# A decoder layer on one core: the scan's levels ahead of the weight splits, its table transfers later, and one unit moved behind the branch's output

## The chip, the cores and the metric

One core of a Trainium2 chip runs the whole kernel. The metric is the device time of the core in microseconds, lower is better. The kernel before has a median of 922.0 us in three runs (921.9 to 927.62).

## The reference

One layer of a hybrid decoder for 512 prompt tokens and 64 sample tokens (8 sequences of 8), all in float32. Tokens are normalised, projected by one wide matrix into queries, keys, values, the input u of a state-space branch and two gates; an attention branch and the state-space branch are merged with sigmoid gates; then come an output projection, a squared-ReLU MLP and a per-layer embedding.

```
h = rms_norm(x, g_mix);  proj = h @ w_in        # q, k, v, u, gate_a, gate_s
o = attend(rms_norm(q), rms_norm(k), v, sb_bias)
y_ssm, h_last = s5_branch(u, h0, ...)           # complex diagonal scan over time, 32 groups of 64 states
ssm_out = (gelu(y_ssm) @ w_glu_val) * sigmoid(gelu(y_ssm) @ w_glu_gate)
x = x + (sigmoid(gate_a) * (o @ w_attn_out) + sigmoid(gate_s) * ssm_out) @ w_out
x = x + square(relu(rms_norm(x, g_mlp) @ w_up)) @ w_down
x = x + (p @ w_ple) * sigmoid(rms_norm(x, g_ple) @ w_ple_gate)
```

The state-space branch is computed by chunks of 8 time steps: S = the state that each of the 64 prompt chunks adds, a scan over the chunks in six doubling levels, and y = (a table of responses) x u + (a table CA of output powers) x (state before the chunk).

## The kernel before, in words

Every dense product is cut into units: a block of weights of 1024 columns times all 576 tokens. A weight block is loaded by SyncE into one of five raw buffers (wraw), rounded by ScalarE to a high part (whi, line 1361) and completed by VectorE to a low part (wlo, line 1774, the helper `lower`), in one of three split buffers (NSPLIT, line 54). TensorE then makes three products a block (high x high, high x low, low x high), 48 matmuls a unit, into one of two PSUM slots that alternate (`dense_job`, line 137); it waits for wlo and until the slot's last result but one has been read.

The order of all work is one hand-written list of events in `schedule_of`. Each engine walks the same list and does its own part of each event, in that order; nothing overtakes on an engine. `unit()` (line 161) first calls `flush()` (line 146), which puts the splits that have become possible (a unit's buffers are free once the unit three earlier is consumed) into the list, then the unit. So the split of unit n+2 stands right ahead of unit n. `begin(k)` flushes too and issues a first part of the next unit's products, to stand ahead of something that TensorE might have to wait for.

The stretch around the change runs these units of `w_in` (numbers are places in the list of units): 12 to 19, gate blocks 8 to 15; 20 to 23, the values v; 24 to 27, gate blocks 0 to 3. ScalarE evicts a gate unit into one of two staging buffers gst (line 1442), and GpSimd stores it to DRAM (`gates_spill`, line 1276, one DMA on GpSimd's queue, semaphore `gate_out`). Ahead of the eviction of gate turn t (unit 12 is turn 0) ScalarE waits until the store of turn t-2 has landed (line 1440). GpSimd issues that store only when its own walk of the list comes to the unit.

Beside the units run the parts of the scan:

- `scan` level 0 to 5 on VectorE (line 2097): two products into sc, then three additions into the states Hb (helper line 1750). After level 5 `final` makes the last states. In the loop at line 316, a call of `flush()` stands ahead of each level from 1 on.
- `vs` (ScalarE) copies the response table out of PSUM; `vd` (GpSimd, line 1208) makes a diagonal dti, adds it to vs and stores vs to DRAM (vs_spill); `tload` (GpSimd, line 1230) waits until that store has landed and issues eight DMAs that lay it out as the table Tm.
- `swap_out`/`swap_in` (GpSimd, line 1237): two DMAs that send half of a pair of tables to DRAM, a wait until both have landed, and two DMAs that bring them back into the other half of the partitions. `tables` does this for CA, `states` for the scanned Hb (it first waits for the scan). All of them are counted on two semaphores, vs_spilled and t_in.
- `y` 0 to 3 (TensorE, two banks each; it waits at y 0 for all twelve of t_in's DMAs), with a gelu on ScalarE and a store `y_spill` on GpSimd (line 1255), and `sfinal`, the last states.
- `vout` 0 to 4 turns v to token order. ScalarE's first copy of it (line 1596) waits until all four y_spill stores have landed. vout 4 reuses the bank of vout 0.

```
for lvl in range(6):          # before
    if lvl:
        flush()
    event("scan", lvl)
    ...
    unit()
```

Of the kernel before, what the change touches and what calls it, by code (L numbers as in the profile page):

```python
# [124 lines left out]
def schedule_of(units):  # L125
# [7 lines left out]
    def job(name, place):  # L133
        jobs[name] = (place, uses[place])
        uses[place] += 1

    def dense_job(name):
        job(name, only[0] if only else DENSE + dense[0] % 2)
        dense[0] += 1

    def event(*name, place=None):
        ev.append(name)
        if place is not None:
            job(name if len(name) > 1 else name[0], place)

    def flush():
        while pending:
            event(*pending.pop(0))

    def consumed(name):  # L150

        used.add(name)
        while ahead[0] < len(tasks):
            task = tasks[ahead[0]]
            slots = [place[task] + s for s in range(2 if task[0] == "split" else 1)]
            if any(user.get(s - 2 * NSPLIT) not in used | {None} for s in slots):
                break
            pending.append(task)
            ahead[0] += 1

    def unit(k=1, split_first=True):
        for _ in range(k):
            if split_first:
                flush()
            event("unit", n[0])
            consumed(("split", n[0]))
            for j in range(units[n[0]][3]):
                dense_job(("m", n[0], j))
            n[0] += 1
# [36 lines left out]
    def begin(k1):  # L206

        flush()
        event("part", n[0], begun.get(n[0], 0), k1)
        begun[n[0]] = k1  # L210
# [103 lines left out]
            event("s", i, part, place=2 * (i % 2) + part)  # L314
    event("tzero")
    for lvl in range(6):
        if lvl:
            flush()
        event("scan", lvl)
        if lvl == 5:  # L320
            event("final")
        unit()
        if lvl == 0:
            for t in range(5):
                event("kout", t, place=t % 4)
        if lvl == 1:
            for odd in range(2):
                event("vs", odd, place=odd)
            event("swap_out", "tables")
        if lvl == 2:  # L330
            event("swap_in", "tables")
            event("vd")
        if lvl == 3:
            event("tload")
        if lvl in (3, 4):
            unit()
    event("swap_out", "states")
    event("swap_in", "states")
    unit()
    unit()  # L340
    begin(4)
    for q in range(4):
        for side in range(2):
            event("y", q, side, place=2 * (q % 2) + side)
        if q % 2 == 0:
            unit()
        elif q == 1:
            begin(4)
            event("pairqk", 0)
    event("sfinal", place=0)  # L350
    for t in range(5):
        event("vout", t, place=t % 4)
    only.append(DENSE)
# [218 lines left out]
def build(nc, i, o):  # L572

    units = units_of()
    schedule, jobs = schedule_of(units)
    ctx = ExitStack()
    with ctx:

        def semaphore(name):
            return ctx.enter_context(nc.semaphore(name))  # L580
# [30 lines left out]
        vs_spilled = semaphore("vs_spilled")  # L611
# [350 lines left out]
        def full(job):  # L962

            return full_of(job), jobs[job][1] + 1
# [131 lines left out]
        def _(pool):  # L1096
# [85 lines left out]
            for e in schedule:  # L1182
                k, a = e[0], e[1:]
# [46 lines left out]
                elif k == "tload":  # L1230

                    pool.wait_ge(tm_zero, 1)
                    pool.wait_ge(vs_spilled, 16 * 3)
                    for n in range(CH):
                        pool.dma_start(Tm[GC * n:GC * n + GC, :, GC * n:P],
                                      vs_d[:, :, 0:P - GC * n]).then_inc(t_in, 16)
                elif k in ("swap_out", "swap_in"):
# [5 lines left out]
                    if k == "swap_out":  # L1243
                        if a[0] == "tables":
                            for odd in range(2):
                                pool.wait_ge(*full(("vs", odd)))
                        else:
                            pool.wait_ge(scanned, 7)
                        pool.dma_start(memory[0], part_im[0:NS]).then_inc(vs_spilled, 16)
                        pool.dma_start(memory[1], part_re[NS:P]).then_inc(vs_spilled, 16)  # L1250
                    else:
                        pool.wait_ge(vs_spilled, 16 * (2 if a[0] == "tables" else 5))
                        pool.dma_start(part_re[NS:P], memory[0]).then_inc(t_in, 16)
                        pool.dma_start(part_im[0:NS], memory[1]).then_inc(t_in, 16)
                elif k == "y" and a[1] == 1:
                    q = a[0]
# [489 lines left out]
        def _(vector):  # L1746
# [147 lines left out]
            for e in schedule:  # L1894
                k, a = e[0], e[1:]
# [201 lines left out]
                elif k == "scan":  # L2097

                    lvl = a[0]
# [15 lines left out]
                elif k == "final":  # L2115
# [10 lines left out]
                    tt(Fh[:, 0], Fh[:, 0], t9[1][:, 1], ALU.subtract).then_inc(count.up(dve_steps), 1)  # L2126
                    tt(Fh[:, 1], Fh[:, 1], t9[1][:, 0], ALU.add).then_inc(count.up(dve_steps), 1)
                    vector.wait_ge(*count.last)
                    vector.wait_ge(vs_spilled, 16 * 3)
                    nc.vector.tensor_copy(Fo[:].rearrange("q i (n p) -> q i p n", p=GP), Fh[:]).then_inc(  # L2130
                        count.up(fo_ready), 1)
                elif k == "pairqk":
# [97 lines left out]
                elif k == "ysplit":  # L2230
                    q = a[0]
# [40 lines left out]
                elif k == "prod":  # L2272

                    q, j = pairs.index(a[0]), a[1]
# [611 lines left out]
```

## Time and profile before

| | value |
|---|---|
| runs | 927.62, 921.9, 922.0 us; median 922.0 |
| the profiled execution | 927.62 us, span in the trace 925.9 us |
| TensorE busy | 906.0 us (98%) |
| VectorE, ScalarE, GpSimd busy | 603.8, 443.2, 97.0 us |
| DMA | 105.7 MB, mean 114 GB/s |

Times in the trace count from the start of the span, in us. A timeline row gives start, duration, engine, line, operation, what is written and read, how many instructions are merged, and in brackets the idle time of the engine just before with the work that ended it. PE is TensorE, DVE VectorE, ACT ScalarE, POOL GpSimd. PEclk is the clock granted to TensorE as a share of 2.4 GHz. For a DMA, the time to landing counts from its issue.

### The profile page before, as it was taken

The numbers are of one execution on the slowest core, as the hardware profiler recorded it, in microseconds if no ns is written. First come the engines' busy times: TensorE is split into PE (matmuls) and PEld (weight loads), VectorE is DVE, ScalarE is ACT, GpSimd is POOL, SyncE is SP. The second block draws the span as 40 slices with busy tenths as digits, with TensorE's granted clock in tenths as the row PEclk, the third lists the DMA queues.
The fourth block names the chain that finished last, engine by engine and source line by source line (L and its number), as shares of the span: only waits on it lengthen the run. The fifth ranks groups of instructions, "written<-read, shape, count | busy, mean of one in ns | idle before, by whom it ended". The sixth has DMA issues, their size and how long they took to land.

```text
span 925.9 us, 17543 instructions
## 1 busy us (share of the span) xinstructions
PE 906.0 (98%) x7350; PEld 882.5 (95%) x7350; DVE 603.8 (65%) x815; ACT 443.2 (48%) x663; POOL 97.0 (10%) x151
## 2 busy tenths in 40 slices
PE   6999999998999999999999999999999999999998
PEld 5999998998999889999999999999999999999998
DVE  6689699810777746474568666666676666778453
ACT  7446333233876544544356544444444444446532
POOL 5390036102001210100000000000000000000000
PEclk9999999999999999999999999999999999999999
DMA  8521579844423576522323322223323223242202
GB/s 229 131 83 45 155 214 189 198 117 131 124 72 100 194 274 217 171 69 71 90 69 92 92 88 83 86 88 91 92 76 94 84 91 91 92 137 71 70 4 99
DMA packets 135333, 105.71 MB, mean 114 GB/s; under 512 B 18688, under 2 KB 124536, under 8 KB 134968
## 3 DMA queue, kind: packets, MB, share of 16 engines
q1 hardware_dynamic: 129096, 83.38, 30.6%
q0 software_dynamic: 6064, 21.19, 8.0%
q8 instruction: 58, 0.95, 0.4%
q14 instruction: 19, 0.16, 0.1%
q10 hardware_dynamic: 96, 0.04, 0.0%
HBM read 90.48 MB, written 13.98 MB: 113 GB/s over the span
## 4 chain that ended last, share of the span: by engine, by line
PE 88%; DVE 6%; ACT 3%; issue 1%; DMA 1%; SPq 0%; ACTq 0%; DVEq 0%; POOLq 0%
PE dense L2324 62%; PE banks L2324 19%; PE scoreA L2324 3%; PE banks L2511 2%; DVE Hb L1750 1%; DVE sc L1750 1%; DMA xtok<-in_x_prompt 1%; PE scoreB L2324 1%; ACT whi L1361 1%; DVE wlo L1774 1%; DVE Llo L1774 1%; ACT t L1655 1%; DVE t L2148 1%; DMA y_spill<-ygelu 0%; DVE Ssum L1750 0%
## 5 line engine op out<-in xcount | busy, mean ns | idle before, releaser
L1774 DVE TENSOR_TENSOR wlo<-wraw,whi 128x1024 fp32r<-128x1024 f32 (+2 forms) x139 | 152.7, 1103 | 108.9 <-ACT whi L1361 96.9
L2324 PE MATMUL dense<-hid,whi 128*128 128x256 f32 (+1 forms) x1024 | 176.5, 294 | 0.1
L2324 PE MATMUL dense<-act_hi,whi 128*128 128x256 f32 (+1 forms) x736 | 168.5, 300 | 2.5 <-DVE wlo L1774 2.2
L2324 PE MATMUL dense<-act_hi,wlo 128*128 128x256 f32 (+1 forms) x736 | 164.5, 295 | 0.0
L2324 PE MATMUL dense<-act_lo,whi 128*128 128x256 f32 (+1 forms) x736 | 164.3, 295 | 0.0
L2324 PEld LDWEIGHTS dense<-hid,whi 128*128 128x128 f32 x1024 | 152.3, 187 | 0.5 <-issue 0.5
L1361 ACT CAST whi<-wraw 128x1024 fp32r<-128x1024 f32 x100 | 109.9, 1101 | 45.6 <-PE banks L2324 44.1
L2324 PEld LDWEIGHTS dense<-act_hi,whi 128*128 128x128 f32 x736 | 125.0, 190 | 5.7 <-DVE wlo L1774 2.4
L2324 PEld LDWEIGHTS dense<-act_lo,whi 128*128 128x128 f32 x736 | 125.3, 189 | 0.0
L2324 PEld LDWEIGHTS dense<-act_hi,wlo 128*128 128x128 f32 x736 | 125.1, 189 | 0.0
L2324 PE MATMUL dense<-hid,wlo 128*128 128x256 f32 (+1 forms) x512 | 108.8, 293 | 0.0
L2324 PEld LDWEIGHTS dense<-hid,wlo 128*128 128x128 f32 x512 | 85.3, 187 | 0.0
L2324 PE MATMUL banks<-XT,whi 128*128 128x288 f32 x416 | 83.7, 294 | 0.0
L1377 ACT CAST whi<-wsum 128x512 fp32r<-128x512 f32 x52 | 32.3, 621 | 86.2 <-PE dense L2324 63.5
L1855 DVE TENSOR_TENSOR R<-R,dense 128x576 f32<-128x576 f32 x64 | 48.0, 750 | 34.7 <-PE dense L2324 34.6
L2324 PEld LDWEIGHTS banks<-XT,whi 128*128 128x128 f32 x416 | 66.4, 188 | 0.0
L2324 PE MATMUL banks<-XT,wlo 128*128 128x288 f32 x208 | 61.3, 295 | 0.0
L1154 POOL DMA_DIRECT2D ptok<-in_p_prompt x4 | 2.2, 546 | 445.0 <-PE banks L2324 433.1
L2324 PE MATMUL dense<-yh,whi 128*128 128x256 f32 (+1 forms) x256 | 47.9, 300 | 0.6 <-ACT sg L1452 0.3
L2324 PE MATMUL banks<-act_hi,wlo 128*128 128x288 f32 x156 | 45.9, 294 | 0.0
L2324 PE MATMUL banks<-act_lo,whi 128*128 128x288 f32 x156 | 45.9, 294 | 0.0
L2324 PE MATMUL banks<-act_hi,whi 128*128 128x288 f32 x156 | 45.8, 294 | 0.0
(375 smaller groups left out, 1592.9 us busy)
## 6 DMA issues: line engine op xcount, KB each, us to landing
wraw<-in_w_in SPq DMA_DIRECT2D x32, 512.0 KB, 5.7
wraw<-in_w_up SPq DMA_DIRECT2D x32, 512.0 KB, 4.1
wraw<-in_w_down SPq DMA_DIRECT2D x32, 512.0 KB, 4.2
gates_spill<-gst POOLq DMA_DIRECT2D x16, 288.0 KB, 3.3
page<-in_cache_k SPq DMA_DIRECT2D x16, 256.0 KB, 8.7
page<-in_cache_v SPq DMA_DIRECT2D x16, 256.0 KB, 7.3
wraw<-in_w_out SPq DMA_DIRECT2D x8, 512.0 KB, 4.1
wraw<-in_w_ple_gate SPq DMA_DIRECT2D x8, 512.0 KB, 4.1
```

Source lines behind the costliest of these rows:

```text
L1154: pool.dma_start(ptok[0:n, t % 2, :], src).then_inc(x2_in[t % 2], 16)
L1361: nc.scalar.copy(by_channel(u, whi[:, wslot(u), :]), by_group(u, wraw[:, u % NRAW, :])).then_inc(count.up(w_hi), 1)
L1377: nc.scalar.copy(wblock(whi, u, j), src).then_inc(count.up(w_hi), 1)
L1655: nc.scalar.activation(t1[h % 2][:], zflat(h), ACT.Exp, bias=bias[:, h:h + 1]).then_inc(count.up(z_free), 1)
L1750: return nc.vector.tensor_tensor(out=out, in0=in0, in1=in1, op=op)
L1774: return nc.vector.tensor_tensor(out=lo, in0=whole, in1=f32(hi), op=ALU.subtract)
L1855: nc.vector.tensor_tensor(out=R[:, m % 8, :], in0=R[:, m % 8, :], in1=prod(job), op=ALU.add).then_inc(count.upto(*read(job)), 1)
L2148: nc.vector.scalar_tensor_tensor(out=t2[h % 2][:], in0=zflat(h), scalar=bias[:, h:h + 1], in1=t1[h % 2][:], op0=ALU.add, op1=ALU.max).then ...
L2324: return nc.tensor.matmul(out, lhsT, rhs, start=start, stop=stop, skip_group_check=True)
L2511: return nc.tensor.transpose(out, in_, ident[0:rows, 0:rows])
```

## The change

The change edits the list of events, and three counts that follow from it.

```diff
@@ -314,8 +314,6 @@
     event("tzero")
     for lvl in range(6):
-        if lvl:
-            flush()
         event("scan", lvl)
         if lvl == 5:
             event("final")
@@ -326,17 +324,15 @@
         if lvl == 1:
             for odd in range(2):
                 event("vs", odd, place=odd)
+        if lvl == 3:
+            event("vd")
+            event("tload")
             event("swap_out", "tables")
-        if lvl == 2:
             event("swap_in", "tables")
-            event("vd")
-        if lvl == 3:
-            event("tload")
         if lvl in (3, 4):
             unit()
     event("swap_out", "states")
     event("swap_in", "states")
-    unit()
     unit()
     begin(4)
     for q in range(4):
@@ -344,10 +340,12 @@
             event("y", q, side, place=2 * (q % 2) + side)
         if q % 2 == 0:
             unit()
-        elif q == 1:
+        else:
             begin(4)
+        if q == 1:
             event("pairqk", 0)
     event("sfinal", place=0)
+    unit()
     for t in range(5):
         event("vout", t, place=t % 4)
@@ -1230,7 +1228,7 @@
-                    pool.wait_ge(vs_spilled, 16 * 3)
+                    pool.wait_ge(vs_spilled, 16)
@@ -1249,7 +1247,7 @@
-                        pool.wait_ge(vs_spilled, 16 * (2 if a[0] == "tables" else 5))
+                        pool.wait_ge(vs_spilled, 16 * (3 if a[0] == "tables" else 5))
@@ -2126,7 +2124,7 @@
-                    vector.wait_ge(vs_spilled, 16 * 3)
+                    vector.wait_ge(vs_spilled, 16)
```

Read as orders, it does three things.

1. On VectorE each scan level from 1 on stands ahead of the split that stood ahead of it: scan 0, split 15, scan 1, split 16, scan 2, split 17, scan 3, split 18, split 19, scan 4, and so on, where before it was scan 0, splits 15 and 16, scan 1, split 17, scan 2, split 18, scan 3, splits 19 and 20, scan 4. ScalarE's order stays the same here.
2. On GpSimd the order after the store of unit 14 was: swap_out tables, store of 15, swap_in tables, vd, store of 16, tload, stores of 17 to 19, swap of the states. It becomes: stores of 15 and 16, vd, tload, swap_out tables, swap_in tables, stores of 17 to 19, swap of the states.
3. On TensorE the four y parts begin after half of unit 22, where before they began after half of unit 23. Unit 24 is cut in two as well, its first half stands between y 3 and sfinal and its second between sfinal and vout 0; before, all of unit 24 stood ahead of sfinal, around y 2.

## Rows read from the trace of the kernel before

**Rows 1.** The page's first part: busy time, share of the span, instructions.

```profile
PE 906.0 (98%) x7350; PEld 882.5 (95%) x7350; DVE 603.8 (65%) x815; ACT 443.2 (48%) x663; POOL 97.0 (10%) x151
```

**Rows 2.** TensorE's waits, 110 to 260 us: total, times, longest, in us.

```profile
PE banks L2511 <- ACT vtok L1598: 3.0, 1, 3.0
PE dense L2324 <- DVE wlo L1774: 2.2, 1, 2.2
PE banks L2511 <- ACT sst L1614: 0.8, 1, 0.8
```

**Rows 3.** Timeline of TensorE: first products of units 19, 25 and 26.

```profile
161.84 0.85 PE L2324 MATMUL dense<-act_hi,whi 128*128 128x256 f32 x2 [2.19 <-DVE wlo L1774]
...
222.40 0.51 PE L2324 MATMUL dense<-act_hi,whi 128*128 128x256 f32 x2
...
230.35 0.28 PE L2324 MATMUL dense<-act_hi,whi 128*128 128x256 f32 x1
```

**Rows 4.** Windows: busy us (x) of PE, PEld, DVE, ACT, POOL; PEclk, DMA, GB/s.

```profile
162.00:164.00 2.00, 2.00 (x9) 2.00 (x10) 1.97 (x2) 0.00 (x0) 0.00 (x0) 0.50 1.09 114
...
224.00:226.00 2.00, 2.00 (x10) 2.00 (x10) 1.14 (x1) 0.83 (x1) 0.95 (x2) 0.50 0.87 313
```

**Rows 5.** Timeline of ScalarE: evictions of the gate units 16, 18 and 19.

```profile
147.04 0.65 ACT L1442 ACTIVATE gst<-dense 128x576 f32<-128x576 f32 x1 [4.73 <-PE dense L2324]
...
159.69 0.65 ACT L1442 ACTIVATE gst<-dense 128x576 f32<-128x576 f32 x1 [4.72 <-PE dense L2324]
...
169.97 0.65 ACT L1442 ACTIVATE gst<-dense 128x576 f32<-128x576 f32 x1 [8.70 <-PE dense L2324]
```

**Rows 6.** Timeline of VectorE: splits 15 to 19 and scan levels 1 to 3.

```profile
126.81 2.35 DVE L1774 TENSOR_TENSOR wlo<-wraw,whi 128x1024 fp32r<-128x1024 f32 x2
129.20 4.29 DVE L1750 TENSOR_TENSOR sc<-Hb,sq 128x1952 f32<-128x1952 f32 x2
133.53 4.49 DVE L1750 TENSOR_TENSOR Hb<-Hb,sc 128x1952 f32<-128x1952 f32 x3
139.93 1.22 DVE L1774 TENSOR_TENSOR wlo<-wraw,whi 128x1024 fp32r<-128x1024 f32 x1 [1.92 <-ACT whi L1361]
141.19 4.16 DVE L1750 TENSOR_TENSOR sc<-Hb,sq 128x1888 f32<-128x1888 f32 x2
145.38 6.08 DVE L1750 TENSOR_TENSOR Hb<-Hb,sc 128x1888 f32<-128x1888 f32 x3
...
152.63 3.89 DVE L1750 TENSOR_TENSOR sc<-Hb,sq 128x1760 f32<-128x1760 f32 x2
156.56 4.09 DVE L1750 TENSOR_TENSOR Hb<-Hb,sc 128x1760 f32<-128x1760 f32 x3
160.56 2.35 DVE L1774 TENSOR_TENSOR wlo<-wraw,whi 128x1024 fp32r<-128x1024 f32 x2
```

**Rows 7.** Timeline of GpSimd: vd, tload, and the swap of the states.

```profile
143.50 2.76 POOL L1105 TENSOR_TENSOR dti<-ident,dd 16x512 f32<-16x512 f32 x1
146.34 3.07 POOL L1105 TENSOR_TENSOR vs<-vs,dti 16x512 f32<-16x512 f32 x1
...
155.24 4.91 POOL L1235 DMA_DIRECT2D Tm<-vs_spill  x8 [4.42 <-DMA vs_spill<-vs]
...
178.83 0.56 POOL L1249 DMA_DIRECT2D hb_spill<-Hb  x1 [7.37 <-DVE t L1750]
...
183.81 0.52 POOL L1253 DMA_DIRECT2D Hb<-hb_spill  x1 [3.87 <-DMA hb_spill<-Hb]
```

**Rows 8.** Landing of the four table DMAs of the swap (two out, two back).

```profile
DMA to landing us min/median/max: 4.6/6.9/9.5
```

**Rows 9.** DMA issues: KB each, median us to landing (124.5, 159.3, 160 to 161, 184).

```profile
gates_spill<-gst POOLq DMA_DIRECT2D x1, 288.0 KB, 2.4
...
Tm<-vs_spill POOLq DMA_DIRECT2D x1, 32.0 KB, 8.0
...
gates_spill<-gst POOLq DMA_DIRECT2D x2, 288.0 KB, 8.0
...
Hb<-hb_spill POOLq DMA_DIRECT2D x2, 288.0 KB, 4.4
```

## The prediction

> **What bounds the kernel now.** I read the page first: TensorE is busy for 98% of the span and no other engine for over 65% [rows 1]. So the time is TensorE's work plus its gaps. Then TensorE's waits around the change. There are two places: 2.2 us for the low part of a split, and 0.8 and 3.0 us at vout, for ScalarE [rows 2]. The timeline shows the first ahead of unit 19 [rows 3]. Both waits cost more than themselves, since the granted clock reads 0.50 (1.2 GHz of 2.4) just after each, with TensorE idle before [rows 4]. ScalarE evicts a unit as it ends: units 16 to 18 end 12.65 us apart, so a unit takes 6.33, but 10.28 pass between the ends of 18 and 19, 3.95 too many [rows 5]. That is a wait of about 2.35 and 1.6 of slow clock. Unit 25 takes 7.95 after the wait at vout, again 1.6 too many [rows 3]. The two places cost 3.95 + 3.86 + 1.6 = 9.4 us. This is all that the change can win here, 1.0% of the time.
>
> **Part 1, the scan levels ahead of the splits.** VectorE's instructions are the same. Level 1 takes 8.8 us, level 2 10.2, level 3 8.0, a split 1.2 [rows 6]. In level 2 the additions take 6.08 where their neighbours, one level up and one down, take 4.49 and 4.09, so 1.8 too many; GpSimd's addition into vs (3.07) runs beside them [rows 6, 7]. Once VectorE no longer stands still for split 17 (1.9 us idle [rows 6]), the chain runs: level 0 ends at 126.8, split 15 at 128.0, level 1 136.8, split 16 138.0, level 2 without GpSimd beside it (8.55) 146.6, split 17 147.8. TensorE wants split 17 when unit 16 ends, 146.85 [rows 5]: a wait of 1.05, not seen before. It is shorter than any wait here with a slow clock behind it, so I take no slow clock for it; with one it would be 1.6 more. Level 3 has vd beside it now (GpSimd adds into vs from about 151 to 154), so I give it the 1.8: 8.0 + 1.8, and split 18 ends at 158.8. TensorE wants it at 147.9 + 6.33 = 154.2: a wait of 4.7, and 1.6 of slow clock. Without the 1.8 it waits 2.9. Split 19 follows at once, and the old wait at unit 19 is gone. Levels 4 and 5 then end before anything needs them. From here unit 18 ends at 166.8, 19 at 173.1, 20 at 179.4, where unit 21 wants to start; with nothing lost after unit 16 it would be 172.1.
>
> **Part 2, the swap after tload.** GpSimd's instructions and DMAs are the same too, but now two landings are waited for in a row with the store of unit 17 queued behind them. That store is what ScalarE waits for ahead of evicting unit 19 (turn 7 waits for turn 5), and unit 21 needs the PSUM slot of unit 19. The chain:
> - The eviction of unit 16 ends at 147.7 [rows 5], its store is issued by 148.3. vd: 2.76 + 3.07 [rows 7] with small gaps, 154.2. From the end of the addition to the first Tm load passed 155.24 - 149.41 = 5.83 [rows 7]: 160.0. Eight issues, 4.9: 165.0.
> - swap_out is issued at 165.0 and 165.5. The last Tm load lands 8.0 after its issue at 159.5, that is 167.5 [rows 9], now 4.8 later: 172.3. The two table DMAs (576 KB each) are on the same queue. Below: as on an empty queue, where the first landed 4.6 after its issue and the second near 6.8 [rows 8], so 172.3. Above: 2.7 for each behind the Tm loads, 177.7. A third row, two gate stores behind the Tm loads that landed 0.7 apart [rows 9], gives 2.6 for the same bytes, 174.9. I take 176.5, nearer to the table DMAs' own pace.
> - swap_in is issued 176.5 to 177.5, the store of unit 17 right behind. The last load of the tables took 9.5 from its issue, 10.0 from the first's [rows 8], with a weight load beside it; the stores took 7.3. Few weight loads fall there now, so 8.0: 184.5, and the store's 0.7 behind it: 185.2.
> - ScalarE evicts unit 19 in 0.65, and unit 21 starts at 186.1, where it wanted 179.4: a wait of 6.7, and 1.6 of slow clock.
>
> That the store lands behind the loads, and not in the 2.4 us that it takes alone, rests on the same row: behind the Tm loads two such stores took 8.0 [rows 9]. Before, the store of unit 17 also stood behind tload, but landed at 168, ahead of the end of unit 19 at 170, and cost nothing. This cover is what the change uses up.
>
> **Part 3, y earlier, half a unit and sfinal ahead of vout.** The instructions are the same. After y 3 TensorE has 6.33 us of products ahead of vout; the waits there were 3.86, so they go, and with them 1.6 of slow clock [rows 2, 3]. At y 0 the question is the states. GpSimd reaches their swap only behind the store of unit 19, that is 0.6 after 186.1. From the first issue to the landing of the last load took 178.83 to 184.3 + 4.8 [rows 7, 9] (the last of two loads whose median is 4.4), 10.3: 197.0. TensorE is through unit 21 at 186.1 + 7.9 and through half of 22 at 197.2. So y 0 just does not wait, with 0.2 to spare; any microsecond more in that chain shows one to one. ScalarE does its splits 22 and 23 and eviction 20 after 186 and before they are wanted at 194.
>
> **Sum.** After: 1.05 + 4.7 + 1.6 + 6.7 + 1.6 = 15.7. Before: 9.4. The change costs 6.3 us. The profiled execution took 927.62 (span 925.9), so one like it would take 933.9; the median of before is 922.0, 5.6 lower, and I put the difference onto that: 928.3 us. The two early waits do not add to the later one: GpSimd's chain starts at unit 16, so whatever unit 18 waits less, unit 21 waits more.
>
> **Rivals.**
> - *The queue drains fast.* Both pairs of table DMAs move at the pace at which the gate stores landed behind the Tm loads (0.7 us for 288 KB [rows 9]). Out: 174.9. Back and the store, 2.4 for one store and 0.7 for each further 288 KB: near 181. Unit 21 starts at 181.6, a wait of 2.2 and the slow clock; in all 11.1 against 9.4, 923.7 us. For it: these stores. Against it: the table DMAs alone were slower [rows 8], over 64 partitions each. The Trainium skill, "DMA: Bandwidth & Descriptors", section "Anatomy of one DMA — SWDGE (gpsimd) path", would side with this rival: it fits a GpSimd DMA by 2.0 us plus its bytes at 436 GB/s. An estimate by that page for 1.18 MB is 4.7 us, where the first pair took 7.3 here [rows 8]; by its figure the sum would be near this rival's.
> - *The store is not held up.* swap_out lands as on an empty queue, at 172.3, and the store of unit 17, issued at 173.5, lands in 4 us, beside the loads and not behind them. Unit 19 is then evicted at 178.6, before unit 21 wants the slot. What remains is 1.05 + 4.7 + 1.6 and 1.0 at y 0 (GpSimd's chain to the states ends at 190, half of unit 22 at 189): 8.3 against 9.4, so 1.1 faster, 920.9 us. If level 3 is not slowed, 1.8 less again. It decides for this side if the store of unit 17 lands by 180. Against it: the 8.0 of the two stores.
> - *The chain is longer yet.* Tables out 2.7 each behind the Tm loads (177.7), back in the full 10.0, the store behind: 188.5 or later, and then the states' swap a microsecond or two longer than TensorE's work. Unit 21 waits 10, y 0 one more: 10.3 more than before, 932.3 us. This one alone is over 1% slower.
> - *The change does not do what it says*, in that the order on VectorE stays as it was because the splits are bound by ScalarE: then split 18 waits less, but unit 21 still waits for the store, and the sum is that of the forecast.
>
> **Chances.** Forecast 0.50, fast drain 0.18, store not held up 0.14, longer chain 0.18. About 1% is what a measurement of this kernel tells from no change; the forecast is 0.7% slower, so within it. Faster by over 1% would need all 9.4 us back with nothing new late: 0.02. Slower by over 1% is the last rival: 0.17. The rest, 0.81, lies within. The range, 918.5 to 933.0, holds all four but for their ends: the low one is the second rival without the slowed level, the high one the third.
>
> **What would show it.** In the changed profile: TensorE waits for wlo at units 17 (1.05) and 18 (4.7), none at 19; GpSimd's first DMA back of the tables near 176.5; the store of unit 17 issued at 177.5, landed near 185; ScalarE idle ahead of the eviction of unit 19 until then, and TensorE ahead of unit 21 behind it; y 0 near 197; no wait at vout. The prediction is wrong if that store lands by 180, if a wait of over 2 us stands at y 0, or if level 3's additions keep their 4.1 us (the early wait is then shorter, the sum the same).

## The result, and the profile after

The changed kernel takes 937.05 us (median of six runs, 935.48 to 942.23), the kernel before 922.54 (six runs). The ratio is 1.0155, with a 95% interval of 1.0126 to 1.0185: slower by 1.6%, where 0.7% was forecast. The profiled execution of the changed kernel took 937.27 us, its span is 935.5.

The page's first part, of the changed kernel: busy time, share of the span, instructions. The work is that of [rows 1]; only the span grew.

```profile
PE 906.8 (97%) x7350; PEld 882.5 (94%) x7350; DVE 604.4 (65%) x815; ACT 443.1 (47%) x663; POOL 96.3 (10%) x151
```

TensorE's waits in the changed kernel, 110 to 260 us (total, times, longest), to be read beside [rows 2]. The waits at vout are gone. In their place stand one for ScalarE's eviction of a gate unit, two for splits, and a short one for the states.

```profile
PE dense L2322 <- ACT gst L1440: 9.1, 1, 9.1
PE dense L2322 <- DVE wlo L1772: 5.3, 2, 4.5
PE banks L2322 <- DMA Hb<-hb_spill: 0.6, 1, 0.6
```

TensorE's timeline after each of them: units 17, 18 and 21, and y 0.

```profile
147.08 0.54 PE L2322 MATMUL dense<-act_hi,whi 128*128 128x256 f32 x2 [0.79 <-DVE wlo L1772]
...
158.12 0.85 PE L2322 MATMUL dense<-act_hi,whi 128*128 128x256 f32 x2 [4.53 <-DVE wlo L1772]
...
188.44 0.82 PE L2322 MATMUL dense<-act_hi,whi 128*128 128x256 f32 x2 [9.14 <-ACT gst L1440]
...
200.88 0.44 PE L2322 MATMUL banks<-UT,Tm 128*128 128x72 f32 x2 [0.58 <-DMA Hb<-hb_spill]
```

ScalarE's timeline, evictions of units 16, 17, 18, 19 and 21. Up to unit 16 this profile stands 0.7 earlier than [rows 5].

```profile
146.33 0.65 ACT L1440 ACTIVATE gst<-dense 128x576 f32<-128x576 f32 x1 [4.74 <-PE dense L2322]
...
153.63 0.65 ACT L1440 ACTIVATE gst<-dense 128x576 f32<-128x576 f32 x1 [5.71 <-PE dense L2322]
...
166.69 0.66 ACT L1440 ACTIVATE gst<-dense 128x576 f32<-128x576 f32 x1 [11.47 <-PE dense L2322]
...
187.64 0.65 ACT L1440 ACTIVATE gst<-dense 128x576 f32<-128x576 f32 x1 [19.37 <-DMA gates_spill<-gst]
...
197.17 0.64 ACT L1433 COPY vT<-dense 128x576 f32<-128x576 f32 x1 [6.46 <-PE dense L2322]
```

Read as in the prediction, a unit being 6.33: 7.30 between units 16 and 17 is 1.0 too many, 13.06 to unit 18 is 6.7 too many, and 30.48 for the three units 19 to 21 is 11.5 too many. The first gelu of y 0 stands at 204.26, 7.1 behind the last of these rows, where the same stretch takes 6.2 without a wait: 0.9. Sum 20.1 us.

GpSimd's timeline, with the chain that ends in the late eviction. The store of unit 17 is the first of the last row's two.

```profile
147.83 2.14 POOL L1103 TENSOR_TENSOR dti<-ident,dd 16x512 f32<-16x512 f32 x1
150.05 2.94 POOL L1103 TENSOR_TENSOR vs<-vs,dti 16x512 f32<-16x512 f32 x1
...
157.93 4.91 POOL L1233 DMA_DIRECT2D Tm<-vs_spill  x8 [4.09 <-DMA vs_spill<-vs]
162.84 0.58 POOL L1247 DMA_DIRECT2D ca_spill<-CA  x1
...
178.00 0.53 POOL L1251 DMA_DIRECT2D CA<-ca_spill  x1 [14.06 <-DMA ca_spill<-CA]
...
179.03 1.13 POOL L1274 DMA_DIRECT2D gates_spill<-gst  x2
```

GpSimd stood for 14.1 us until the tables were out, and the store of unit 17, whose data lay ready since 154.3, went out at 179. The two stores landed 8.6 after issue (median), so ScalarE stood 19.4 us and TensorE 9.1.

### The profile page after: what moved, and what is told of

Read it like the earlier page. It is cut to its first block, busy times and chain, and to the rows that moved or that the text cites. A ratio compares the mean times of both kernels' runs of the same rounds, so it can differ in the third digit from the quotient of the medians.

```text
span 935.5 us, 17543 instructions
## 1 busy us (share of the span) xinstructions
PE 906.8 (97%) x7350; PEld 882.5 (94%) x7350; DVE 604.4 (65%) x815; ACT 443.1 (47%) x663; POOL 96.3 (10%) x151
## 4 chain that ended last, share of the span: by engine, by line
PE 86%; DMA 5%; DVE 3%; ACT 3%; POOL 1%; issue 1%; SPq 0%; ACTq 0%; DVEq 0%; POOLq 0%
PE dense L2322 60%; PE banks L2322 19%; PE scoreA L2322 3%; PE banks L2509 2%; DMA ca_spill<-CA 2%; DMA gates_spill<-gst 1%; PE scoreB L2322 1%; DMA xtok<-in_x_prompt 1%; DVE Llo L1772 1%; DMA Hb<-hb_spill 1%; ACT t L1653 1%; DVE t L2146 1%; ACT whi L1359 1%; DMA hb_spill<-Hb 1%; POOL Tm L1233 0%
```

## The experiments

All ratios are against the kernel before, run on the same chip in the same job. Its median there was 924.96 for the kernel before and each part alone; 923.53 for part 2 undone, the tables back behind the stores, the tables out first and the cover at vout; 924.94 for half of the tables and the halved level 2; and 922.99 for part 1 undone. Three of the experiments are a single execution and have no ratio: the kernel before once more, the tables back behind the stores, and half of the tables. "Chain theory" is the prediction's chain on GpSimd and VectorE.

**The kernel before, once more.** No edit.

> The kernel before, once more, for a second profile of it. Theory 'basis': the profiled execution of before (927.62) was an unlucky one and sits 5 us over its median; then this one reads 921 to 924, and the two gaps of the first profile (3.95 us around unit 19, 3.86 us at vout with 1.6 us of slow clock behind) are smaller in it by about 5 us together, most likely the one at vout, where a y_spill store took 4.5 us to land and its three sisters 2.4. Rival 'elsewhere': the gaps stand as they were and the 5 us come from the start or from the rest of the span.

It took 922.14 us. Its waits on TensorE, 110 to 260 us:

```profile
PE dense L2324 <- DVE wlo L1774: 2.2, 1, 2.2
PE banks L2511 <- ACT vtok L1598: 1.0, 1, 1.0
PE banks L2511 <- ACT sst L1614: 0.8, 1, 0.8
```

The wait for the split is that of [rows 2], the one at vout is 1.0 in place of 3.0. The windows (columns as in [rows 4]) show the other difference: the clock stays whole behind the same 2.2 us of waiting.

```profile
162.00:164.00 2.00, 2.00 (x17) 2.00 (x17) 1.97 (x3) 0.00 (x0) 0.00 (x0) 1.00 1.06 110
```

ScalarE's evictions of units 18, 19 and 20:

```profile
158.78 0.65 ACT L1442 ACTIVATE gst<-dense 128x576 f32<-128x576 f32 x1 [4.73 <-PE dense L2324]
...
168.07 0.65 ACT L1442 ACTIVATE gst<-dense 128x576 f32<-128x576 f32 x1 [7.70 <-DMA gates_spill<-gst]
...
173.88 0.64 ACT L1435 COPY vT<-dense 128x576 f32<-128x576 f32 x1 [4.22 <-PE dense L2324]
```

So this run, which is near the median of 922.54 of the result, pays 2.4 at unit 19 (15.10 between the evictions of units 18 and 20, where two units take 12.66) and 1.8 at vout: 4.2 us, not 9.4. Theory "basis" holds: the profile that the prediction was made from was 5.5 us slower than this one, and 5.1 to 5.2 of it lies in these two places (elsewhere it was 0.9 slower ahead of unit 16 and 0.5 faster in the rest, which nearly cancel). Not every execution is like this one: those of before spread from 921.65 to 927.62 over all jobs, and in all above 924 the mean granted clock is 0.995 to 0.999, where this one has 1.0.

The rows show one thing more. Here ScalarE evicts unit 19 only when the store of unit 17 has landed, 0.5 behind the end of the unit (158.78 + 6.33 + 2.44 = 167.55). In the first profile that store landed 2 us ahead of it. It costs nothing in either, since TensorE wants the slot a unit later, but before the change this store already comes just in time.

**Each part alone.**

```diff
     for lvl in range(6):         # part 1: L1774 and the scan on VectorE
-        if lvl:
-            flush()
         event("scan", lvl)
```

> Part 1 alone: the scan levels ahead of the splits on VectorE, GpSimd's and TensorE's orders as before. By the chain theory GpSimd's vd stays beside level 2, so split 17 ends at about 149.6 and split 18 at 158.8: a wait of about 2.8 at unit 17 with 1.6 to 2.2 of slow clock, and about 1.2 at unit 18, against 3.95 before. 1 to 2.5 us slower than before; no wait at unit 21. Rival (the scan order is what costs the 14 us): over 6 us slower.

Ratio 1.0023 (1.0005 to 1.0042), about 2 us slower, as the chain theory had it (1 to 2.5). TensorE waits 2.6 and 1.3 for splits 17 and 18; none at unit 21.

```diff
+        if lvl == 3:              # part 2, with its three counts
+            event("vd")
+            event("tload")
             event("swap_out", "tables")
-        if lvl == 2:
             event("swap_in", "tables")
-            event("vd")
-        if lvl == 3:
-            event("tload")
```

> Part 2 alone: vd, tload, tables out, tables back on GpSimd ahead of the store of unit 17. By the chain theory the eviction of unit 19 comes at 187 to 188 as in the changed kernel, while TensorE wants unit 21 at 176: a wait of about 11 at unit 21 and 2.4 of slow clock, the waits at vout stay. 12 to 14 us slower than before. Rival (the parts are needed together): under 4 us.

Ratio 1.0173 (1.0140 to 1.0206), 15 to 16 us slower, a little over the 12 to 14 that were expected. Its waits on TensorE:

```profile
PE dense L2323 <- ACT gst L1441: 8.9, 1, 8.9
PE dense L2323 <- DVE wlo L1773: 2.4, 1, 2.4
PE banks L2323 <- DMA Hb<-hb_spill: 1.7, 1, 1.7
```

The 1.7 at y 0 was not expected. GpSimd sends the states out only here (timeline of GpSimd):

```profile
192.10 0.55 POOL L1248 DMA_DIRECT2D hb_spill<-Hb  x1 [7.36 <-DVE t L1749]
```

It waits for VectorE. Level 5 of the scan stands behind split 22 there, and split 22 waits for ScalarE, which stands at the eviction of unit 19. So the late store delays the scan too.

```diff
     event("swap_in", "states")    # part 3
-    unit()
     unit()
     begin(4)
 ...
-        elif q == 1:
+        else:
             begin(4)
+        if q == 1:
             event("pairqk", 0)
     event("sfinal", place=0)
+    unit()
```

> Part 3 alone: y one unit earlier, and unit 24 partly between y 3 and vout. The states land at 189 as before, y 0 wants them at 185.6: a wait of about 3.5 with 1.6 to 2 of slow clock, and the waits at vout (3.86 and 1.6 of slow clock in the first profile) go. 0 to 1 us faster than the profile of before; against the median of before up to 4 us slower if its usual execution has a smaller gap at vout.

Ratio 1.0051 (1.0034 to 1.0068), 5 us slower, where up to 4 was expected: y 0 waits 4.9 for the states in place of 3.5, the granted clock behind it reads 0.50, and only 1.8 at vout is there to win in a run like the second profile.

**The changed kernel with one part undone.** Part 2 undone (the diff above, reversed):

> The changed kernel with part 2 undone: GpSimd's order and its three counts as before, the other two parts kept. Chain theory: store of unit 17 is out before tload's successors, so the 9.1 us ahead of unit 21 and their slow clock go, and the states are back (GpSimd's chain to them near 180 as in the run of part 1 alone) before y 0 wants them at 186. What stays is part 1's loss at units 17 and 18 (5.7 us against 2.5 in a usual run of before) and part 3 now only gains (1.8 at vout). 0 to 2.5 us slower than before, 12 to 14 faster than the changed kernel. Rival (the parts hurt each other in another way, or y early costs by itself as it did alone): 5 us or more slower than before.

Ratio 0.9994 (0.9982 to 1.0007): all of the loss is gone. With the scan levels ahead of the splits, the states are on their way out at 174.5 and back before the early y 0 wants them, so part 3 costs nothing here. The rival falls. Part 2 costs 15 to 16 us alone, and without it nothing is lost: it is the cause of the loss.

Part 1 undone:

> The changed kernel with part 1 undone: the splits stand ahead of the scan levels again, GpSimd's new order and the early y stay. Theory 'part 1 put two weight loads onto the Tm loads': splits 18 and 19 end 10 us apart again, so do the weight loads that wait for them, the last Tm load lands 8 to 9 us after its issue in place of 12, and unit 19 is evicted near 183.5 in place of 187.6. But level 5 of the scan now stands behind split 22, which waits for ScalarE behind that eviction, so the states' swap begins near 192 as in the run of part 2 alone, and y 0, one unit earlier than there, waits 7 to 9 us: slower than the changed kernel by 3 to 8 us, 940 to 946. Rival (each part's loss stands for itself): part 1 alone cost 2 us, so without it the changed kernel gets 2 us faster.

Ratio 1.0243 (1.0226 to 1.0260), 945.79 us, at the slow end of what was expected and against the rival: taking away a part that cost 2 us alone made the kernel 8 us slower (22.8 over before in its job, where the changed kernel was 14.5 over it). The eviction of unit 19 did come at 183.25 in place of 187.64, but y 0 waited:

```profile
PE dense L2324 <- ACT gst L1442: 8.7, 1, 8.7
PE banks L2324 <- DMA Hb<-hb_spill: 8.1, 1, 8.1
```

The Tm loads land as expected, 8.1 after issue for the last. Minimum, median and maximum of the eight, here and then in the changed kernel:

```profile
DMA to landing us min/median/max: 4.8/8.0/8.7
```

```profile
DMA to landing us min/median/max: 4.9/12.0/12.3
```

**What makes the store of unit 17 late.** Three edits of the changed kernel. First, the tables come back behind the stores:

```diff
-            event("swap_in", "tables")
         if lvl in (3, 4):
             unit()
+        if lvl == 4:
+            event("swap_in", "tables")
```

> The changed kernel with only the return of the tables moved, behind the stores of units 17 to 19. Chain theory: the store of unit 17 lands near 178, ScalarE evicts unit 19 in time, no wait at unit 21; but the states' swap now queues behind the tables' return and y 0 waits 6 to 8 us, with 2 of slow clock. The loss moves from unit 21 to y 0 and shrinks by some 3 us: 932 to 935 us. Rival (the wait at unit 21 comes from the scan order): unit 21 still waits 9 us.

No wait at unit 21, as expected. But y 0 waits 10.8, not 6 to 8, and the one execution took 942.16 us, slower than the changed kernel where 3 us faster was expected. The states' swap stood behind the tables' return in the same queue:

```profile
hb_spill<-Hb POOLq DMA_DIRECT2D x2, 288.0 KB, 9.4
```

With no tables ahead of them they landed in 3.6 (before) or 4.4 (changed, behind one gate store). The place of the loss was right, its price was not.

Second, the tables go out ahead of tload, with one landing to wait for in place of two in a row:

```diff
             event("vd")
-            event("tload")
             event("swap_out", "tables")
+            event("tload")
             event("swap_in", "tables")
```

> The changed kernel with swap_out ahead of tload (one landing waited for in place of two in a row; tload and swap_in both wait for all three stores). Chain theory: both stores have landed near 161, tload is issued 161.5 to 166.5, the tables' return at once behind it, the store of unit 17 at 168 and landed near 180: 1 to 3 us of wait at unit 21 with 1.6 of slow clock, no more than 1 at y 0. 5 to 9 us slower than before, so 6 to 9 faster than the changed kernel. Rival (the bytes ahead in the queue set it, whatever the order): landed near 187 as before this edit, same time as the changed kernel.

Ratio 1.0134 (1.0115 to 1.0154), 936.04 us, where 5 to 9 us over before was expected: the rival's answer. The store of unit 17 is issued 9 us earlier, at 169.9, and lands 16 us later; unit 19 is evicted at 186.27 in place of 187.64. Here it is what lies ahead of the store in the queue that counts, and hardly when GpSimd gets to issue it. The median of the three gate stores from there on:

```profile
gates_spill<-gst POOLq DMA_DIRECT2D x3, 288.0 KB, 16.3
```

Third, one DMA of each pair of the tables' swap is left out, so half of the exchange of CA is not made (the two that stay, and the counts, are fitted):

```diff
                     if k == "swap_out":
 ...
-                        pool.dma_start(memory[0], part_im[0:NS]).then_inc(vs_spilled, 16)
+                        if a[0] == "states":
+                            pool.dma_start(memory[0], part_im[0:NS]).then_inc(vs_spilled, 16)
 ...
-                        pool.dma_start(part_re[NS:P], memory[0]).then_inc(t_in, 16)
+                        if a[0] == "states":
+                            pool.dma_start(part_re[NS:P], memory[0]).then_inc(t_in, 16)
```

> The changed kernel with one DMA of each pair of the tables' swap left out (half of CA goes out and comes back, the other half of the pair is not swapped, which leaves out part of the tables' exchange). Theory 'bytes in the queue': GpSimd's queue drains one after the other, Tm loads in about 12 us from their first issue, then 3.7 for each table DMA out and near 4 for each back; with one of each left out the store of unit 17 lands 6 to 8 us earlier, near 180, the wait at unit 21 falls from 9.1 to 1 to 3, and the run is 7 to 9 us faster than the changed kernel: 928 to 931. Rival 'two landings in a row': fixed latencies set it, and half the bytes save under 3 us.

The one execution took 932.73 us, 4.5 less than the changed kernel's profiled run; between the two theories. Against the medians of before in the two jobs the saving would be 6.7, which lies between them too. The wait at unit 21 is 4.7 in place of 9.1. GpSimd's timeline:

```profile
162.58 0.58 POOL L1249 DMA_DIRECT2D ca_spill<-CA  x1
176.65 0.55 POOL L1254 DMA_DIRECT2D CA<-ca_spill  x1 [13.49 <-DMA ca_spill<-CA]
```

On the way out, half the bytes saved 1.1 us (14.1 from issue to the return, for 15.2): most of that time goes to the Tm loads ahead of them, the last of which took 11.8. On the way back (176.65 to the eviction at 183.42, against 178.00 to 187.64) they saved 2.9.

**Two versions that beat both.** Something for TensorE ahead of vout, nothing moved:

```diff
     event("sfinal", place=0)
+    begin(6)
     for t in range(5):
```

> The kernel before with one line more: the first six of the eight weight blocks of unit 25 stand between sfinal and vout 0, nothing else moved. Both waits at vout (1.8 us in a usual run, 3.9 and 1.6 of slow clock where the last y_spill store lands late) go: 1.5 to 3.5 us faster than before (0.2 to 0.4%). Rival (the split of unit 27, now ahead of ScalarE's copies for vout, or unit 25's slot brings a new wait): no gain.

Ratio 0.9967 (0.9955 to 0.9979), 919.88 us: 3 us faster, as expected, and no wait at vout. With it, level 2 of the scan in two pieces, so that VectorE's 1.9 us of idle time ahead of split 17 [rows 6] is used (VectorE's own part of the event, fitted to the two pieces, is left out here):

```diff
+        if lvl == 2:
+            event("scan", lvl, 0)     # first product
         if lvl:
             flush()
-        event("scan", lvl)
+        event("scan", lvl, 1)         # the rest; of the other levels, all
```

> The kernel before with the cover at vout (six weight blocks of unit 25 between sfinal and vout 0) and with scan level 2 cut in two on VectorE: its first product stands ahead of split 17, where VectorE stood still for 1.9 us, the rest behind it. Expected: split 19 ends 1.7 us earlier, the wait at unit 19 falls from 2.2 to about 0.6 with no slow clock, on top of the 3 us of the cover: 4 to 5.5 us faster than before (0.4 to 0.6%). Rival: split 17 now ends 0.2 later and something else was behind unit 19 (the store of unit 17 that its eviction waits for), so nothing beyond the cover's 0.33%.

Ratio 0.9931 (0.9911 to 0.9951), 918.78 us: 6 us faster, where 4 to 5.5 was expected. Part of this is the slower before of its job (924.94, where the cover alone had 923.53): its own median is 1.1 below that of the cover alone. The rows agree with a step of that size: the wait at unit 19 falls from 2.2 to 0.3, but a short one for the states appears at y 0. So the second edit gains about 1 us beyond the cover, against the rival. TensorE's waits:

```profile
PE banks L2330 <- DMA Hb<-hb_spill: 0.6, 1, 0.6
PE dense L2330 <- DVE wlo L1777: 0.3, 1, 0.3
```

## Why the prediction was wrong

The direction, the places and the chain that ends in the late store were right. What was wrong were sizes, two of them large, and they left the time 4 us above the range.

- **"The two places cost 3.95 + 3.86 + 1.6 = 9.4"**, taken off, and the difference put onto the median of before. This step failed by the most. The 9.4 belong to the profiled execution, which was 5.6 us over the median; the second profile, at 922.14, pays 4.2. The prediction named the 5.6 us and did not ask where they sat. They sat in the very terms that the change takes away, so subtracting them from the median counted them twice: 5.2 us.
- **"The last Tm load lands 8.0 after its issue, now 4.8 later: 172.3"** was mis-sized. It took 12.0, so 174.3, or 175.0 on the prediction's clock, 2.7 late. With part 1 splits 18 and 19 end together at 159.2, and the two weight loads that wait for them are issued together with the Tm loads (from 158.1; the Tm loads from 157.9). The last Tm load took 12.0 and 11.8 in the two further runs with both orders (tables back behind the stores, half of the tables), but 8.1 with part 1 undone and 8.2 with part 2 alone. The prediction carried the 8.0 over without asking what part 1 does to the weight loads. That it is the weight loads that slow the Tm loads is read from these timings; no run moves the weight loads alone. The tables went out 3.7 behind them (4.2 assumed); tables back and store took 9.5 (8.7 assumed). Unit 19 was evicted 3.0 later than forecast, and unit 21 lost 11.5 in place of 8.3.
- **Slow clock.** Beyond the waits of 4.5 and 9.1 in the profile, units 18 and 21 lost 2.2 and 2.4, where 1.6 was assumed for each: 1.4 more. The 1.6 was a little low for such a reading: beyond the wait of 2.19, the first profile lost 1.8 at unit 19, and the second 0.25 with the clock whole.
- **y 0** lost 0.9 in place of nothing. From the first issue of the states' swap (189.12) to y 0 (200.88) passed 11.8 us, where 10.3 was assumed. The prediction gave that cover 0.2 us and said that any more would show one to one.
- **Right:** 1.0 at unit 17 (1.05 forecast), 4.5 at unit 18 (4.7), none at unit 19, the wait at vout gone, the store of unit 17 behind the tables' return as the cause of the wait at unit 21, slow additions beside vd (the three of level 3 took 5.08 and the products 4.76, together 1.9 too many; 1.8 forecast).
- **The rivals.** "The queue drains fast" and "not held up" fall with the landing times, since the store of unit 17 landed at about 187.6 and neither near 181 nor by 180; by the Trainium skill, "DMA: Bandwidth & Descriptors", section "Anatomy of one DMA — SWDGE (gpsimd) path", a pair of table DMAs would be an estimated 4.7 us, and with the store behind it 5.4; the pair back with a store took 9.5 here, so the measurement decides against it. "The chain is longer yet" was closest, with 10 at unit 21 and one at y 0; its terms add up to 10.5 more than before, not 10.3.

After: 20.1 us for 15.7 forecast. Before: 4.2 for 9.4. That is 15.9 against 6.3; the medians differ by 14.5.

## What to carry to other kernels

Before a forecast from one profile, ask how far that execution lies from the median and in which gaps the difference sits; a change that removes just those gaps wins only what a usual run pays. Ask of a small store what stands ahead of it in its queue: here it landed behind the bulky swap wherever the swap was put ahead of it, and issuing it 9 us earlier brought it in only 1.4 us earlier. Parts of a change are not to be added up: the scan order cost 2 us alone and saved 8 beside the others.

## What the runs showed of the hardware

- The same wait of 2.2 us on TensorE was followed by the granted clock at 0.50 in one execution [rows 4] and by 1.00 in another of the same kernel (the window above). So the price of a short wait varies from run to run, here by 1.5 us (16.60 between the evictions of units 18 and 20 in the one, 15.10 in the other).
- Two GpSimd instructions of the same shape took 2.76 and 3.07 us beside VectorE's scan [rows 7] and 1.06 and 2.09 in the run of part 2 alone; the latter's rows:

```profile
147.12 1.06 POOL L1104 TENSOR_TENSOR dti<-ident,dd 16x512 f32<-16x512 f32 x1
148.25 2.09 POOL L1104 TENSOR_TENSOR vs<-vs,dti 16x512 f32<-16x512 f32 x1
```

VectorE lost about 2 us there as well: a split took 2.33 where 1.22 is usual, and the additions of level 2 took 5.22, where they take 4.35 in the changed kernel, which has no vd beside them:

```profile
141.54 4.35 DVE L1748 TENSOR_TENSOR Hb<-Hb,sc 128x1888 f32<-128x1888 f32 x3
```

In before, part 1 alone, part 2 alone and the changed kernel vd stood beside different work of VectorE, and each time that work took 1.7 to 2.0 us longer.
